# A decoder layer on eight cores: the up and down projections as undivided fp32, in column tiles and bands

### Which function is being tuned?

```python
hn2 = _rmsnorm(x, g_norm2) * (1.0 + sc2) + sh2          # D_MODEL = 2048
u = hn2 @ w_up                                          # 2048 x 12288
uc, ffn_conv_new = _causal_dwconv(u, ffn_conv_prev, w_ffn_conv, b_ffn_conv)
ug, uv = jnp.split(uc, 2, axis=-1)
x = x + gt2 * ((jax.nn.gelu(ug) * uv) @ w_down)         # 6144 x 2048
```

### Which lines change?

The units of up and down are no longer halved. The 64 own rows (MAIN) are multiplied as plain fp32, the blocks of a unit in turn in the column tiles that begin at 0 and 64 of one bank; the other 10 rows (EXT) in four bands of 32 in a second bank, one block in each band. So the bank holds two partial sums and the second bank four. ScalarE copies both banks out, and the turn adds the partial sums up: it multiplies by a 128x64 constant (`fold`) and a 128x10 constant (`edge`) instead of transposing. The halves of the rows (`hn2`, both halves of `gated`, `gv`) go, with the steps that made them.

```diff
+MAIN = 64
+EXT = QS - MAIN
+UNDIVIDED = ("up", "down")
 def halved(kind):
-    return kind not in ("col", "ada")
+    return kind not in ("col", "ada") + UNDIVIDED
...
-ROWS = {"ada": 98, "q": QS, "gl": QS, "out": QS, "up": QS, "down": QS, "xl": P, "k": P, "v": P}
+ROWS = {"ada": 98, "q": QS, "gl": QS, "out": QS, "up": P, "down": P, "xl": P, "k": P, "v": P}
...
-    for step, i in (("x2sum", 0), ("x2pre", 0), ("rs2", 0), ("h2", 0), ("hn2hi", 0), ("h2", 1), ("hn2lo", 0), ("hn2hi", 1)):
+    for step, i in (("x2sum", 0), ("x2pre", 0), ("rs2", 0), ("h2", 0), ("h2", 1)):
         now(step, i)
...
-        later(7, "gated", j)
-        later(8, "gatedlo", j)
...
             elif kind in ("out", "up", "down"):
                 bank[kind, g] = turn % 4
+                if kind in UNDIVIDED:
+                    edge[kind, g] = 4 + turn % 2
+                    use.append(edge[kind, g])
...
+                def undivided_part(u, kind, g, part):
+
+                    begin, last = part == 0, part == parts_of(kind) - 1
+                    w, rows = raw[SLOT[u]], {"up": h2, "down": gated}[kind]
+                    pe.wait_ge(sem(f"w_loaded{SLOT[u]}"), 16 * SLOT_LOADS[u])
+                    for j in range(KK):
+                        at = MAIN * (j % 2)
+                        pe.matmul(ps[at:at + MAIN, BANK[kind, g], :], rows[:, KK * part + j, 0:MAIN], w[:, j, :],
+                                  start=begin and j < 2, stop=last and j >= KK - 2)
+                    for j in range(KK):
+                        ins = pe.matmul(ps[32 * j:32 * j + EXT, EDGE[kind, g], :], rows[:, KK * part + j, MAIN:QS], w[:, j, :], start=begin, stop=last)
+                    ins.then_inc(sem("unit_done"), 1)
...
                     if kind == "up" and g == 0:
-                        pe.wait_ge(sem("hn2_ready"), part + 1)
+                        pe.wait_ge(sem("h2_ready"), part + 1)
...
+                        elif kind in UNDIVIDED:
+                            pe.matmul(out[:, QS * t:QS * t + MAIN], tile, const("fold", MAIN))
+                            ins = pe.matmul(out[:, QS * t + MAIN:QS * t + QS], evx[:, P * t:P * t + P], const("edge", EXT))
                         else:
                             ins = pe.transpose(out[:, QS * t:QS * t + QS], tile, const("ident", QS, QS))
...
-                    act.activation(ev[e % EV][0:n, :], ps[0:n, BANK[kind, g], :], ACT.Copy).then_inc(sem("taken_by_act"), 1)
+                    ins = act.activation(ev[e % EV][0:n, :], ps[0:n, BANK[kind, g], :], ACT.Copy)
+                    if kind in UNDIVIDED:
+                        if EVX_OF[kind, g]:
+                            act.wait_ge(sem("short_made"), EVX_READ[EVX_OF[kind, g] - 1] + 1)
+                        ins = act.activation(evx[:], ps[:, EDGE[kind, g], :], ACT.Copy)
+                    ins.then_inc(sem("taken_by_act"), 1)
...
-                    dve.tensor_tensor(gv[j % 2][:], gg[j % 2][:], uc[1][j % 2][:], ALU.mult).then_inc(sem("gv_ready"), 1)
-
-                def gated_low(j):
-                    dve.wait_ge(sem("gated_hi"), j + 1)
-                    k = slice(MT * j, MT * j + MT)
-                    dve.tensor_tensor(gated[:, 1, k, :], gv[j % 2][:], gated[:, 0, k, :], ALU.subtract).then_inc(sem("gated_ready"), 1)
+                    dve.tensor_tensor(gated[:, MT * j:MT * j + MT, :], gg[j % 2][:], uc[1][j % 2][:], ALU.mult).then_inc(sem("gated_ready"), 1)
```

More of the change, by code:

```diff
@@ L75 @@
 F_W, F_B, F_ST, NF = 0, 288, 384, 576
+MAIN = 64
+EXT = QS - MAIN
 C, NCONST = {}, 0
-for _n, _s in (("tri", P), ("ones", P), ("ident", P), ("score_mask", KB * QN), ("new_mask", NH * NS), ("halo", 1), ("row", 1),
+for _n, _s in (("tri", P), ("ones", P), ("ident", P), ("fold", MAIN), ("edge", EXT), ("score_mask", KB * QN), ("new_mask", NH * NS), ("halo", 1), ("row", 1),
                ("eights", NS), ("next_eights", NS), ("strips", 2), ("pick", 64)):
@@ L263, in make_plan @@
     flush()
-    for step, i in (("x2sum", 0), ("x2pre", 0), ("rs2", 0), ("h2", 0), ("hn2hi", 0), ("h2", 1), ("hn2lo", 0), ("hn2hi", 1)):
+    for step, i in (("x2sum", 0), ("x2pre", 0), ("rs2", 0), ("h2", 0), ("h2", 1)):
         now(step, i)
-    for n, step, i in ((1, "h2", 2), (1, "hn2lo", 1), (1, "hn2hi", 2), (2, "h2", 3), (2, "hn2lo", 2), (2, "hn2hi", 3), (3, "hn2lo", 3)):
+    for n, step, i in ((1, "h2", 2), (2, "h2", 3)):
         later(n, step, i)
@@ L362, in make_banks @@
 def make_banks():
-    bank, free, taken, ev, holder = {}, {}, {}, {}, {}
+    bank, edge, free, taken, ev, evx, holder = {}, {}, {}, {}, {}, {}, {}
     n = {"act": 0, "dve": 0}
@@ L390, in make_banks @@
             holder[bank[kind, g]] = ("act", n["act"])
+            if kind in UNDIVIDED:
+                holder[edge[kind, g]] = ("act", n["act"])
+                evx[kind, g] = len(evx)
             taken[kind, g] = ("act", n["act"])
@@ L399, in make_banks @@
                 taken[kind, g, part, b] = (eng, n[eng])
-    return bank, free, taken, ev
-BANK, FREE, TAKEN, EV_OF = make_banks()
+    return bank, edge, free, taken, ev, evx
+BANK, EDGE, FREE, TAKEN, EV_OF, EVX_OF = make_banks()
 READER = {"turn": "dve", "vrows": "dve", "qnorm": "act", "kn": "act", "gate_r": "act", "gate_i": "act", "z": "dve", "cum": "dve",
@@ L441 @@
         EV_READ[EV_OF[_e[1] if _e[0] == "turn" else ("v", _e[1])]] = SHORT[_e][0]
+EVX_READ = {EVX_OF[_e[1]]: SHORT[_e][0] for _e in PLAN if _e[0] == "turn" and _e[1] in EVX_OF}
 class Chain:
@@ L523, in build_program @@
         tmp("under_gated", [P, KT, T])
-        gated = tmp("gated", [P, 2, NFF, QS], F32R)
+        gated = tmp("gated", [P, NFF, QS])
         upb = [tmp(f"upb{n}", [P, MT, XW]) for n in range(4)]
@@ L573, in build_program @@
         x2, fvec = tmp("x2", [P, KT, QS]), tmp("fvec", [P, NF])
-        hn2, h2, sq2 = tmp("hn2", [P, 2, KT, QS], F32R), tmp("h2", [P, KT, QS]), tmp("sq2", [P, KT, QS])
+        evx, h2, sq2 = tmp("evx", [P, CW]), tmp("h2", [P, KT, QS]), tmp("sq2", [P, KT, QS])
         rs2 = tmp("rs2", [P, QS])
@@ L577, in build_program @@
         uc = [[tmp(f"uc{w}{n}", [P, MT, QS]) for n in range(2)] for w in range(2)]
-        gg, gv = [tmp(f"gg{n}", [P, MT, QS]) for n in range(2)], [tmp(f"gv{n}", [P, MT, QS]) for n in range(2)]
+        gg = [tmp(f"gg{n}", [P, MT, QS]) for n in range(2)]
         fst = tmp("fst", [P, 2 * NFF, 4])
@@ L591, in build_program @@
         vs_tok, ks, ksq = sb("vs_tok", [NS, 2, CW]), sb("ks", [P, NH, NS]), sb("ksq", [P, SEQ])
-        sb("rest_of_ring", [P, 500])
+        sb("rest_of_ring", [P, 420])
         xsq = [a_[0], i_[0]]
@@ L743, in standing @@
                         return hn[:, n, k, MINE:T]
-                    return {"out": mix, "up": hn2, "down": gated}[kind][:, n, k, :]
+                    return mix[:, n, k, :]
                 def low_part(u):
@@ L842, in unit_part @@
                         wide_part(u, kind, g, part, quarter)
+                    elif kind in UNDIVIDED:
+                        if part == 0:
+                            bank_free(kind, g, part, BANK[kind, g])
+                            bank_free(kind, g, part, EDGE[kind, g])
+                        undivided_part(u, kind, g, part)
                     else:
@@ L1237, in norm2 @@
                     act.activation(rs2[:], rs2[:], ACT.Exp, scale=-0.5).then_inc(sem("rs2_ready"), 1)
-                def norm2_high(g):
-                    act.wait_ge(sem("h2_ready"), g + 1)
-                    act.activation(hn2[:, 0, KK * g:KK * g + KK, :], h2[:, KK * g:KK * g + KK, :], ACT.Copy).then_inc(sem("hn2_hi"), 1)
                 def first_tap(G):
@@ L1250, in first_tap @@
                     if j >= 2:
-                        act.wait_ge(sem("gv_ready"), j - 1)
+                        act.wait_ge(sem("gated_ready"), j - 1)
                     for t in range(MT):
@@ L1260, in gelu @@
                     if j >= 2:
-                        act.wait_ge(sem("gv_ready"), j - 1)
+                        act.wait_ge(sem("gated_ready"), j - 1)
                     act.activation(gg[j % 2][:], uc[0][j % 2][:], ACT.Gelu_apprx_tanh).then_inc(sem("gg_ready"), 1)
-                def gated_high(j):
-                    act.wait_ge(sem("gv_ready"), j + 1)
-                    act.activation(gated[:, 0, MT * j:MT * j + MT, :], gv[j % 2][:], ACT.Copy).then_inc(sem("gated_hi"), 1)
                 each(act, high, unit_part,
@@ L1270, in _ @@
                       "kn": key_norm, "zl": scores, "w": weights_, "o": head_high, "zr": page_rows, "spc": page_softplus, "wc": page_weights,
-                      "znl": new_softplus, "wn": new_weights, "os": sample_high, "x2sq": x2_squares, "rs2": norm2, "hn2hi": norm2_high,
-                      "tap1": first_tap, "gelu": gelu, "gated": gated_high})
+                      "znl": new_softplus, "wn": new_weights, "os": sample_high, "x2sq": x2_squares, "rs2": norm2,
+                      "tap1": first_tap, "gelu": gelu})
             @block.vector
@@ L1648, in norm2 @@
```

(12 more changed lines are left out.)

### What does the profiler show before the change?

How to read it: one execution, slowest core, us unless ns; L and a number is a source line. 1 busy time by engine, 2 the same in 40 slices (tenths; PEclk the granted TensorE clock), 3 DMA queues, 4 the chain that set the end, 5 groups by cost and what they waited for, 6 DMA issues and landing times.

```text
span 1106.3 us, 15301 instructions; the slowest of 8 cores (1091.5 to 1106.3 us)
## 1 busy us (share of the span) xinstructions
PE 1002.2 (91%) x4992; PEld 639.9 (58%) x4992; DVE 788.3 (71%) x926; ACT 613.2 (55%) x678; POOL 181.6 (16%) x114
## 2 busy tenths in 40 slices
PE   3789999769999799899899998999999999999998
PEld 2345665536666567675667665666666555555554
DVE  2045534348868776757668778999999888877776
ACT  2312123176565542136613666988898888766565
POOL 0000000000000012110110000576664444100000
PEclk9879999899999899989989998999999999999999
DMA  8999798697866448758689999999999999999994
GB/s 275 343 344 328 271 297 288 193 329 272 266 217 214 191 174 305 290 200 310 224 316 334 345 340 334 339 347 332 339 340 341 336 345 342 331 338 347 332 333 198
DMA packets 47581, 330.33 MB, mean 299 GB/s; under 512 B 5656, under 2 KB 5912, under 8 KB 8976
## 3 DMA queue, kind: packets, MB, share of 16 engines
q1 hardware_dynamic: 43488, 316.90, 83.7%
q0 software_dynamic: 3440, 11.61, 2.9%
q10 hardware_dynamic: 576, 0.84, 0.3%
HBM read 327.92 MB, written 1.41 MB: 298 GB/s over the span
## 4 chain that ended last, share of the span: by engine, by line
PE 55%; DMA 28%; DVE 7%; issue 4%; ACT 3%; SPq 1%; POOL 0%; DVEq 0%; ACTq 0%; POOLq 0%
PE ps L768 17%; PE ps L790 11%; DMA raw<-w_down_t 10%; PE ps L772 9%; PE ps L789 6%; DMA raw<-w_up_t 5%; DMA raw<-w_in_t 4%; PE ps L755 4%; DMA raw<-w_ada_t 3%; DVE w_lo L1324 3%; DMA page<-cache_k_t,idx 2%; DMA raw<-w_ada_cols 2%; ACT w_hi L1017 1%; PE ps L879 1%; PE ps L797 1%
## 5 line engine op out<-in xcount | busy, mean ns | idle before, releaser
L1324 DVE TENSOR_TENSOR w_lo<-raw,w_hi 128x2048 fp32r<-128x2048 f32 x200 | 455.6, 2289 | 88.9 <-ACT w_hi L1017 78.2
L1017 ACT ACTIVATE w_hi<-raw 128x2048 fp32r<-128x2048 f32 x200 | 382.0, 1913 | 176.7 <-DMA raw<-w_in_t 89.2
L768 PE MATMUL ps<-w_hi,hn 128*74 128x512 f32 x896 | 230.9, 400 | 11.5 <-ACT ev L1044 6.7
L768 PEld LDWEIGHTS ps<-w_hi,hn 128*74 128x74 f32 x896 | 127.3, 145 | 89.1 <-issue 18.8
L1747 POOL COPY upb<-fvec 128x8 f32<-128x8 f32 x24 | 120.1, 5010 | 114.6 <-DVE uc L1668 102.3
L772 PE MATMUL ps<-w_lo,hn 128*74 128x512 f32 x448 | 122.8, 396 | 6.0 <-DVE w_lo L1324 6.0
L790 PE MATMUL ps<-hn,w_hi 128*128 128x512 f32 x512 | 125.8, 401 | 0.6 <-ACT vtok L1033 0.6
L790 PEld LDWEIGHTS ps<-hn,w_hi 128*128 128x128 f32 x512 | 95.1, 189 | 36.1 <-issue 15.1
L1044 ACT ACTIVATE ev<-ps 74x512 f32<-74x512 f32 (+2 forms) x58 | 34.1, 588 | 124.1 <-PE ps L755 104.8
L768 PE MATMUL ps<-w_hi,gated 128*74 128x512 f32 x384 | 96.8, 394 | 0.4 <-ACT w_hi L1017 0.4
L772 PEld LDWEIGHTS ps<-w_lo,hn 128*74 128x74 f32 x448 | 63.2, 144 | 51.0 <-issue 15.8
(11 more groups left out here) (236 smaller groups left out, 949.4 us busy)
## 6 DMA issues: line engine op xcount, KB each, us to landing
raw<-w_up_t SPq DMA_DIRECT2D x96, 1024.0 KB, 22.4
raw<-w_ada_t SPq DMA_DIRECT2D x68, 1024.0 KB, 16.2
raw<-w_down_t SPq DMA_DIRECT2D x48, 1024.0 KB, 28.5
raw<-w_in_t SPq DMA_DIRECT2D x40, 1024.0 KB, 10.9
raw<-w_ada_cols SPq DMA_DIRECT2D x28, 1024.0 KB, 9.4
raw<-w_out_t SPq DMA_DIRECT2D x16, 1024.0 KB, 19.7
x<-x_t SPq DMA_DIRECT2D x4, 1040.0 KB, 14.5
c_all<-c_rows SPq DMA_DIRECT2D x1, 2048.0 KB, 18.9
```

Of the source, the lines that this page charges most:

```text
L768: pe.matmul(out, standing(kind, k, n), hi[:, j, :], start=begin and j == 0 and n == 0, stop=False)
L1017: act.activation(high_of(u)[:], raw[SLOT[u]][:], ACT.Copy).then_inc(sem("hi_made"), 1)
L1324: dve.tensor_tensor(w_lo[SLOT[u]][:], raw[SLOT[u]][:], high_of(u)[:], ALU.subtract).then_inc(sem("lo_made"), 1)
```

### How long did it take before?

| | |
|---|---|
| time, median of 3 runs | 1129.38 us (1114.38 to 1133.52) |
| the profiled execution | 1108.88 us, span of its slowest core 1106.3 us |
| TensorE matmuls busy | 1002.2 us (91% of the span) |
| TensorE weight loads busy | 639.9 us (58%) |
| VectorE busy | 788.3 us (71%) |
| ScalarE busy | 613.2 us (55%) |
| GpSimd busy | 181.6 us (16%) |
| DMA | 330.33 MB, mean 299 GB/s |

### What was expected?

With TensorE the only limit, up and down take 24 x 13.2 + 4 x 35.6 = 459 us; with an earlier start and 5 us of tail, 1129 + 25, about 1154, lowered to 1150 us for hidden switches; range 1118 to 1180.

### Faster or slower?

New time over old: 1.0327, so slower.

The changed kernel takes 1153.47 us (median of 4 runs, 1150.24 to 1158.22), the kernel before, timed beside it, 1122.33 us (1114.38 to 1133.52). The ratio is 1.0327, 95% interval 1.0276 to 1.0377. Ratios here compare only executions in which the cores of no whole die show a lower clock, so this one isn't the quotient of the two medians (1.028). The profiled execution took 1153.17 us, the span of its slowest core 1151.6 us.

What follows compares the result with a forecast made beforehand.

Steps and rivals of the forecast that it cites:

- relief of ScalarE and VectorE: In up and down, halving taken off them (1.9 and 2.3 us a unit) isn't what the full stretch waits for.
- column tiles of 64 to run side by side: In up and down, two overlap as the bands do: four products of the 64 rows take 2 x 0.86 us.
- sized a unit at 2.8 us: TensorE's products for one 1 MB unit: 2.58 us, about 2.8 with two switches, no less than before.
- Its own rows: Timeline rows the prediction cited for bands: two units 1.91 us, four 3.62, so 0.86 each, some 0.15 in and out.
- sized a turn at 2.0 us: The turn in up and down: eight fp32 products, 16 instructions, at eight in 0.96 us; 2.0 us instead of 0.2.
- let up begin 3 us earlier: Start of up: some 3 us before the earlier 670.8 us, without its halves.
- its sum of 1154 us: Whole kernel: span ends near 1133 instead of 1106, 27 us more; on the median 1129 + 25, about 1154 us.
- switches that might be hidden: In TensorE's units of up and down: some switches hidden, allowed for by taking 1150 us instead of about 1154.
- The strongest way to the other side: In up and down: free switches, turn loads mostly overlapping, unit under 2.75 us, arrival the limit, end near 1105; faster 0.10.
- the last halving drop from the tail: At the span's end, within the strongest way to the other side: the last halving no longer counts, end near 1105 us.

### Why the direction was right and the size too small

The main cause of the slowdown is the new turn. To add up partial sums it multiplies by constants, eight fp32 products of two instructions each, and takes 1.88 us of TensorE where four transposes took 0.22; there are 28 turns (24 tiles of up, 4 of down), 46.5 us of TensorE more in all. With the undivided products kept and the transposes put back (the adding up and the 10 rows left out) the kernel took 1.002 times the time of before (0.998 to 1.006), against 1.033 (1.028 to 1.038) for the whole change. With the old products kept and only the turn made dear, at 1.70 us, the part from the first product of up to the end grew from 434.8 to 454.1 us.

The books of that part close, with sizes from start times in the timelines and the totals from the runs:

- TensorE's own work before, with start and tail: 412.4 us, measured by letting only half of the weights arrive and halving only these (412.1 to 412.6 over eight cores, one execution).
- The turn: 28 x (1.88 - 0.22) = 46.5 us.
- The products of the 144 units: 144 x (2.845 - 2.77) = 10.8 us.
- Sum 469.7 us; measured 470.1 to 470.2, with full and with half arrival of weights.
- For the dear turn alone: 412.4 + 28 x (1.70 - 0.22) = 453.8; measured 453.8 to 454.3.
- For the undivided products with transposes, which took 0.40 us a turn there: 412.4 + 10.8 + 28 x (0.40 - 0.22) = 428.2; measured 436.3 to 439.0. The 8 to 11 us above that are put down to waits for weights; the rows of one core list 6.2 us of them.

Of 57 us of new TensorE work 35 show in the time, because before the change TensorE had 22 us of waits behind the weights (434.8 - 412.4), and the new work filled these first. These waits began with the transfers: TensorE waited for VectorE, that 47 us for ScalarE, and that 66 us for transfers (core 7, from 700 us on). Without any halving, the undivided products with transposes still waited for weights. That is also why the two parts don't add up one by one: the products alone add 2 us, the dear turn alone 19, both together 35.

Point by point:

- The forecast held that relief of ScalarE and VectorE wouldn't shorten the stretch. Right: VectorE went from 57.7 to 9.6 us of 60, and the end came later.
- It took column tiles of 64 to run side by side, by analogy with the bands. Right: the eight instructions of the four products for the 64 rows take 1.86 us. One fp32 product of 512 columns in the full array took 0.94 us to the next start (498.30 to 499.24 in the kernel before), so four of them one behind the other would have cost some 3.4 to 3.8 us, an estimate from this and from the 0.86 us of the bands.
- It sized a unit at 2.8 us. It took 2.845, since both switches between tiles of 64 and bands of 32 are paid in full: 1.86 and 0.98 us where 2 x 0.86 and 0.86 are the products. Its own rows already gave 0.19 us for going in and out of the bands (1.91 - 2 x 0.86), where it took 0.15. Over 144 units this is 6.5 us of missing size. The Trainium skill, "TensorEngine Tiling (Array Packing)", Key Properties, says that changing the tiling mode, unlike changing the tile, drains the engine. The trace fits, at 0.12 to 0.14 us a change; that a drain is what takes this time it doesn't show.
- It sized a turn at 2.0 us from eight instructions in 0.96 us, 0.12 us each, rounded up. It took 1.88, 3.4 us less over 28 turns. The step was right that the number of instructions, each with its weight load, sets most of the price and not the moving columns: a pair with 64 columns takes 0.27 us (698.32 to 698.59), one with 10 columns still 0.20 (698.59 to 698.79).
- The Trainium skill, "TensorE: Matmul & The Clock Gate", LDWEIGHTS, gives a load of P columns P / 1.2 ns. By that page 128 columns take 107 ns, as an estimate; the measured pace of the turn is 1.88 us / 16 = 117 ns, so the trace agrees roughly. The rows of the loads themselves last 90, 137 and 192 ns for 10, 64 and 128 columns: 0.87 ns a column, near the page's 0.83, on top of some 80 ns that loads close behind one another hide for the most part.
- It let up begin 3 us earlier for want of halves of the rows. From the squares' sum to the first product 4.34 us passed instead of 5.56: 1.2 us, so 1.8 us too much.
- It left out that the first unit runs slowly: it takes 5.44 us, 2.6 more than another, with a granted clock of 0.50 for most of it. The kernel before starts no faster, with 3.66 us for its first eight instructions.
- The terms together: 6.5 - 3.4 + 1.8 + 2.6 = 7.5 us. By its sum the forecast was 27 us more; from the squares' sum to the end the cores of before take 440.5 us on the mean and the changed ones 474.6, so 34.1 more.
- From its sum of 1154 us it stepped down to 1150 for switches that might be hidden. None was. That 1150 us comes so near the measured 1153.5 is in part luck: it stood on 1129.38 us for the kernel before, which over the next runs came out at 1122.33, and this offset made up for a part of the missing size. In terms of the difference it foresaw 20 to 25 us, and about 35 came in this part of the kernel.
- The range (1118 to 1180) held the time; slower had got the largest chance, 0.52. The strongest way to the other side assumed a unit with its share of the turn under 2.75 us; it was 13.26 / 4 = 3.3 in up. It also let the last halving drop from the tail, but VectorE had finished that 1.4 us before TensorE needed it.

### What carries over to other kernels?

When an engine is full and another limit lies just behind it, work moved onto that engine counts in full, less the slack that it had; relief of the others counts for nothing. Cost the place where partial sums are brought together as carefully as the products: here a fold by small fp32 products added four times what the undivided products did (46.5 and 10.8 us of TensorE), and its price went with the number of instructions and hardly with the columns that moved. Letting only half of the data arrive measures an engine's own work: here the eight cores of one execution agreed to half a microsecond.

### What was not expected of the hardware?

- The stretch of the changed kernel is the same to 0.1 us on all eight cores and with half the traffic (470.1 to 470.2), while the same stretch of before, bound in part by arrivals, spreads from 434.0 to 435.8.
- Four transposes take 0.22 us to the next work between products in the full array, and 0.40 us between products in bands and column tiles (750.01 to 750.41, with the undivided products and the transposes put back). What makes the difference wasn't tried.
- The undivided products with the transposes put back did not get under the kernel before, though nothing is halved any more: 436.3 to 439.0 us against 434.0 to 435.8. The transfers leave no room for it. From 700 to 1060 us they ran at 335 to 342 GB/s in both kernels, and the last ones ended 421 to 423 us after the first product of up before (core 7) and 424 to 426 us after it here (core 5).
